# A hybrid gMLP and Mamba-2 layer on eight cores: the next block's v projection, LayerNorm and decay rows placed between the heads, and an opening with plain loads of Wv and h turned by matmuls

## The chip, the cores and the metric

The kernel runs on one Trainium2 chip, the same program on 8 cores. Each core takes one of the 8 prompt streams (4096 tokens) and 4 of the 32 sample streams (64 tokens each); no data passes between cores. The time is device microseconds of the slowest core.

Engines are named as in the profile: PE (TensorE, the matmuls), ACT (ScalarE), DVE (VectorE), POOL (GpSimd), SP (SyncE, which here issues nearly all DMAs; SPq is its queue).

## What is computed

```python
h = rms_norm(x, norm_in_w) @ w_in            # D_MODEL 1024 -> 5648 columns
u, v, g, z, xbc, dt_raw = split(h)           # 1024,1024,1024,1024,1536,16
vn = layer_norm(v, ln_w, ln_b)
mixed = einsum('hts,bcshd->bcthd', w_mask, vn) + bs      # 8 heads, chunks of 128
a_out = u * mixed * silu(g)
xbc = silu(causal_conv(xbc))                 # width 4, per channel
dt = softplus(dt_raw + dt_bias)
y = ssd_scan(xs, dt, a, B, C, h0) + d_skip * xs
b_out = rms_norm(y * silu(z), ssm_norm_w)
y = rms_norm(x + concat([a_out, b_out]) @ w_out, norm_f_w)
```

Returned are y for both kinds of stream, the final states, the last three rows ahead of the convolution, and vn of the sample streams.

## The kernel before, in words

All tensors of a core are cut along its 4352 tokens: 34 tiles of 128 tokens, in nine blocks (`NB`, index m) of four tiles, the last (m = 8, the sample streams) of two. A first phase runs over the nine blocks and leaves its results in DRAM; a second one, the scan, runs over the 34 tiles. Every wait is a semaphore written by hand, and the order on each engine is that of the code: nothing is reordered.

**Opening** (`sp_setup`, `pool_setup`, `pe_setup`, `dve_setup`, L294 to L425). SP loads four tiles of x and 15 constants, among them `Wst` and `Wss` (the mixing weights) and `lnbB`, a row of LayerNorm biases spread over 128 partitions. POOL asks for all weights of w_in through its own software queue, which turns f32 into bf16 on the way: `Wv`, `Wx`, `Wg`, `Wu` (L333 to L366), then `Wz` (L367) and the first half of w_out (`wod`, L368). PE turns the small constants with matmuls against an identity, DVE copies them out; `DVE_PRO` is the count that says that all of it is done.

**h.** ACT sums squares of x (`act_squares`), takes the reciprocal root (`act_rx`), DVE multiplies (`dve_h`, L458), SP stores the rows of h in DRAM (`hd`) and loads them back turned (`dma_start_transpose`, L476) as `xT`, 8 x 128 rows by 512 tokens. This is so for every block; the scan loads `xT` once more in the same way for z (`sp_xT`, L842).

**A block of the first phase** (`pe_project`, L491; with `act_project`, `dve_project`, `pool_project`, `sp_project`). First v: for each of four tiles 8 times two matmuls 512 wide and one 16 wide for dt (L523 to L525). DVE takes mean and variance from PSUM (`bn_stats`, L723), ACT the root (L623) and the normalised rows `xhat` (L630). In between stand the decay rows of the block before: `pe_actot`, `dve_decay`, `pe_agT`, `dve_split`. Then the eight heads h: 8 matmuls each for x, g and u (L506), and four small ones that mix `xhat` (L549). After the heads come four more x groups. The matmul results go through a ring of six half-size PSUM tiles (R0, R1, R2); MO holds the mixing product in two halves, dt and the decay sums. ACT reads x twice (L645, L653) and g once (L665); DVE runs the convolution as three dependent steps per x group (L750, with both inputs in SBUF), u times silu(g) (L777) and the mixing result (L784); ACT applies silu (L658); POOL multiplies the two branches (L819); SP stores. DVE also scales a part of w_out (`stb`, L772).

**The scan** (`pe_scan`, L1033, and its companions). It begins with the eight z groups of block 0 (`z_block`), and POOL, DVE and ACT finish block 8's decay rows inside it. In each pair of tiles SP loads a half block of the convolved rows, once plainly and once turned (L856, L857), rows of decays (L868) and, every fourth tile, `xT` (L842).

## Time and profile before

| | us |
|---|---|
| median of 3 runs | 1547.11 |
| lowest, highest | 1529.13, 1555.16 |
| span of the profiled execution, slowest core (6) | 1563.6 |
| span of the other cores in it | 1504.8 to 1547.5 |
| busy in that span: PE, DVE, ACT, POOL | 1246.8, 870.2, 750.5, 339.9 |

The profiled execution has no time of its own beside its span; 1563.6 us is taken for it, 1.1% over the median. All times of rows are counted from the first instruction of their core. A busy PE is counted from modelled ends of pipelined matmuls, so its share says less than the gaps between groups do.

### The profile page before, as it was taken

The page shows a single profiled execution, that of the slowest core. Times are in us where ns is not written, and L with a number is a line of the kernel's source. Part 1 is how long each engine was busy: PE and PEld are TensorE (multiplying, and loading weights), DVE is VectorE, ACT ScalarE, POOL GpSimd, SP SyncE. Part 2 cuts the span into 40 slices and gives each one's busy share as a digit, 9 for nine tenths or more (in the row PEclk, how much of TensorE's full clock was granted, in tenths as well). Part 3 has the DMA queues.
Part 4 walks back from the last instruction along what each step waited for, and adds up shares of the span by engine and source line. Part 5 has one row for each costly group of instructions (what it writes and reads, how often), then busy time and mean ns, then how long its engine had stood idle before and what let it go on. Part 6 is the DMA issues. An engine that isn't in the chain of part 4 may idle for free.

```text
span 1563.6 us, 23838 instructions; the slowest of 8 cores (1504.8 to 1563.6 us)
## 1 busy us (share of the span) xinstructions
PE 1246.8 (80%) x7246; PEld 623.0 (40%) x7246; DVE 870.2 (56%) x1404; ACT 750.5 (48%) x1330; POOL 339.9 (22%) x247
## 2 busy tenths in 40 slices
PE   0600089898989899898997899989999899998876
PEld 0500034343444444444445444444444444444443
DVE  0210048676777777767776556555655555555543
ACT  0020035554555554545454456565666566656533
POOL 5000002010101111111113113333343333333322
PEclk9955589998999999989997889999999999999998
DMA  6999991414151424232125664545445454545332
GB/s 118 158 190 57 31 257 60 140 61 137 62 144 63 138 73 131 77 95 75 45 80 122 167 179 105 142 117 140 130 137 151 131 131 122 126 113 140 112 95 95
DMA packets 251358, 181.62 MB, mean 116 GB/s; under 512 B 127409, under 2 KB 226625, under 8 KB 251170
## 3 DMA queue, kind: packets, MB, share of 16 engines
q1 hardware_dynamic: 232434, 166.43, 42.6%
q0 software_dynamic: 18800, 13.67, 8.3%
q8 instruction: 62, 1.02, 0.3%
q14 instruction: 62, 0.51, 0.1%
HBM read 104.31 MB, written 62.55 MB: 107 GB/s over the span
## 4 chain that ended last, share of the span: by engine, by line
PE 50%; SPq 11%; DVE 10%; another core or an unknown queue 8%; issue 7%; DMA 6%; ACT 5%; POOL 2%; DVEq 0%; ACTq 0%; POOLq 0%
PE R L506 21%; SPq L857 6%; PE MO L1136 5%; PE R L1049 5%; DVE acc L750 4%; PE MO L1144 3%; DMA yp<-XR 3%; POOL XR L1435 2%; SPq L296 2%; PE R L1069 2%; PE R L1070 2%; PE R L523 2%; PE R L524 2%; DMA Wv<-rd 2%
## 5 line engine op out<-in xcount | busy, mean ns | idle before, releaser
L750 DVE SCALAR_TENSOR_TENSOR acc<-raw,cst,acc 128x512 f32<-128x512 bf16 (+1 forms) x324 | 259.0, 806 | 103.2 <-ACT raw L653 68.3
L819 POOL TENSOR_TENSOR aTr<-mx,ug 128x512 bf16<-128x512 f32 (+1 forms) x72 | 85.6, 1189 | 595.0 <-DVE mx L784 585.7
L523 PE MATMUL R<-Wv,xT 128*128 128x512 bf16 x272 | 109.2, 401 | 126.6 <-DMA xT<-hd 126.6
L506 PE MATMUL R<-xT,Wx 128*128 128x512 bf16 (+1 forms) x864 | 197.9, 379 | 7.3 <-ACT raw L651 7.3
L1435 POOL TENSOR_TENSOR XR<-XR,nf_bc 128x1024 f32<-128x1024 f32 x34 | 79.8, 2348 | 406.5 <-ACT XR L1256 406.5
L1136 PE MATMUL MO<-Wo,aT 128*128 128x512 bf16 x544 | 140.6, 406 | 0.0
L1309 DVE TENSOR_TENSOR ye<-R,Et 128x512 f32<-128x512 f32 x68 | 47.0, 691 | 166.3 <-PE R L1107 166.3
L645 ACT ACTIVATE acc<-R,cst 128x512 f32<-128x512 f32 (+1 forms) x108 | 80.9, 750 | 117.1 <-PE R L506 116.6
L1225 ACT ACTIVATE Mt<-R 128x512 bf16<-128x512 f32 x136 | 79.0, 593 | 114.4 <-PE R L1070 113.0
L506 PE MATMUL R<-xT,Wg 128*128 128x512 bf16 (+1 forms) x576 | 132.3, 374 | 0.0
L506 PE MATMUL R<-xT,Wu 128*128 128x512 bf16 (+1 forms) x576 | 130.6, 370 | 0.0
L1144 PE MATMUL MO<-Wo,bT 128*128 128x512 bf16 x544 | 126.8, 387 | 0.0
L1049 PE MATMUL R<-xT,Wz 128*128 128x512 bf16 (+1 forms) x576 | 124.5, 370 | 0.9 <-ACT silz L1219 0.9
L506 PEld LDWEIGHTS R<-xT,Wx 128*128 128x128 bf16 x864 | 83.2, 101 | 87.6 <-issue 13.7
L524 PE MATMUL R<-Wv,xT 128*128 128x512 bf16 x272 | 109.7, 403 | 0.0
L723 DVE BATCH_NORM_STATS2 sA<-R 128x6 f32<-128x512 f32 x34 | 23.6, 695 | 135.8 <-PE R L524 135.8
L523 PEld LDWEIGHTS R<-Wv,xT 128*128 128x128 bf16 x272 | 28.1, 103 | 164.0 <-issue 136.8
L623 ACT ACTIVATE sA<-sA,cst 128x1 f32<-128x1 f32 x34 | 9.9, 292 | 168.1 <-DVE sA L725 168.0
L658 ACT ACTIVATE actb<-acc 128x512 bf16<-128x512 f32 (+1 forms) x108 | 65.3, 604 | 50.6 <-DVE acc L750 38.7
L506 PEld LDWEIGHTS R<-xT,Wg 128*128 128x128 bf16 x576 | 57.9, 101 | 63.8 <-issue 2.6
L506 PEld LDWEIGHTS R<-xT,Wu 128*128 128x128 bf16 x576 | 57.1, 99 | 61.9
L1049 PEld LDWEIGHTS R<-xT,Wz 128*128 128x128 bf16 x576 | 56.6, 99 | 60.3 <-issue 3.5
(219 smaller groups left out, 2125.0 us busy)
## 6 DMA issues: line engine op xcount, KB each, us to landing
XF<-xp SPq DMA_DIRECT2D x32, 512.0 KB, 3.9
XR<-xp SPq DMA_DIRECT2D x32, 512.0 KB, 3.8
yp<-XR SPq DMA_DIRECT2D x32, 512.0 KB, 2.8
actd<-actb SPq DMA_DIRECT2D x96, 128.0 KB, 1.7
hd<-hb SPq DMA_DIRECT2D x34, 256.0 KB, 2.3
aT<-atd SPq DMA_DIRECT2D x17, 512.0 KB, 5.8
atd<-aTr SPq DMA_DIRECT2D x64, 128.0 KB, 1.9
Wv<-actd SPq DMA_DIRECT2D x9, 768.0 KB, 6.0
```

The source lines that it names most:

```text
L506: ins = nc.tensor.matmul(ring[k % 6][:, 0:T], lhsT=W[:, kk, c * 128:(c + 1) * 128], rhs=X[:, kk, 0:T], start=(kk == 0), stop=(kk == 7))
L523: nc.tensor.matmul(va, lhsT=lh, rhs=Wv[:, kk, 0:512], start=(kk == 0), stop=(kk == 7))
L524: ins = nc.tensor.matmul(vb, lhsT=lh, rhs=Wv[:, kk, 512:1024], start=(kk == 0), stop=(kk == 7))
L645: nc.scalar.activation(out=acc[:, c % 3, 0:T], in_=P, func=AF.Identity, scale=cwb[:, c, 3:4], bias=cwb[:, c, 4:5])
L750: ins = nc.vector.scalar_tensor_tensor(out=A, in0=src, scalar=cwb[:, c, k:k + 1], in1=A, op0=ALU.mult, op1=ALU.add)
L819: aT_ready.inc(nc.gpsimd.tensor_tensor(out=aTr[h % 4][:, 0:T], in0=mx[:, h % 2, 0:T], in1=ug[h % 2][:, 0:T], op=ALU.mult))
L857: ld_half[s].inc(nc.sync.dma_start_transpose(out=xtok[s], in_=actd[m, 0:10, :, c0:c0 + 256].rearrange("c p t -> (c p) t")))
L1049: ins = nc.tensor.matmul(P[b][:, 0:T], lhsT=Wz[:, k, zb * 128:(zb + 1) * 128], rhs=X[:, k, 0:T], start=(k == 0), stop=(k == 7))
L1136: ins = nc.tensor.matmul(O[c], lhsT=aT[f % 2][:, k, 128 * r:128 * r + 128], rhs=Wo[:, k, c * 512:(c + 1) * 512], start=(k == 0), stop=(k = ...
L1144: ins = nc.tensor.matmul(O[c], lhsT=bT[t % 2][:, k, :], rhs=Wo[:, 8 + k, c * 512:(c + 1) * 512], start=(k == 0), stop=(k == 7))
L1225: L_ready.inc(nc.scalar.activation(out=Mt[t % 2][:, 512 * g:512 * g + 512], in_=R1[:, b * 512:b * 512 + 512], func=AF.Exp))
L1435: fin_ready.inc(nc.gpsimd.tensor_tensor(out=XR[(t - 2) % 3][:], in0=XR[(t - 2) % 3][:], in1=nf_bc[:], op=ALU.mult))
```

## The change

The first phase is made to roll. What block m+1 needs of v is computed while block m runs, one tile between the heads (`vslot`: after heads 1, 3, 4 and 5; for m = 0 after 2 to 5). All v tiles go through R2, from where ACT copies them as f32 to a new tile `VS` (`act_v`); DVE takes the statistics from `VS` (`dve_bn`); one cluster of small ACT instructions per block at head 6 does all roots, exponentials and logarithms (`act_cluster`); POOL writes the normalised rows (`normed`). The decay rows of block m are made in block m itself, in heads 0 and 1. The four last x groups stand inside heads 0, 2, 6 and 7 (`XS`, `CO`). The PSUM ring has four tiles in place of six, and the mixing product one half in place of two (`MIX`), so that the mix of head h waits for DVE's reading of head h-1. POOL takes over from DVE the rows of h (`hidden`, two instructions per tile, from tile 8 on) and the scaling of w_out (`scaled`).

In the opening SP loads Wv plainly as f32 into the space of Wg and Wu, and ACT casts it; the other weights are asked for after that. The h of tiles 0 to 7 is turned by PE (`pe_turn`) and copied by DVE, with no trip through DRAM. The order of the setup is new, `lnbB` is one row now, and the biases go through a row of column sums. `Wz` is loaded at head 6 of block 7 into the space of Wv, w_out's first half in block 1. `xT` of each block is stored as it is (`xtd`), and the scan loads it plainly. The z groups of block 0 are computed in block 8 (`ZS`), block 8's decay rows too. The space that the scan's first loads need is that of `VS` now, so `sp_half(0)` and `sp_rfl(0)` stand at the end of the first phase; `diagD` and `sel` are made at the start of the scan.

The core of the diff:

```diff
-        ring = [R0[:, 0:512], R0[:, 512:1024], R1[:, 0:512], R1[:, 512:1024], R2[:, 0:512], R2[:, 512:1024]]
+        ring = [R0[:, 0:512], R0[:, 512:1024], R1[:, 0:512], R1[:, 512:1024]]
+        MIX, DTP = MO[:, 0:512], MO[:, 512:576]
...
+        CO = [0, 8, 1, 2, 9, 3, 4, 5, 6, 10, 7, 11]
+        XS = [[0, 1], [2], [3, 4], [5], [6], [7], [8, 9], [10, 11]]
+        ZS = [[], [], [0], [1], [2], [3], [4, 5], [6, 7]]
...
+        VP = [[R2, R0, R1, R2], [R2, R2, R2, R2]]
+        TP = [[R2, R0, R1, R2], [R2, R2, R2, R2]]
+
+        def vslot(m):
+            return (2, 3, 4, 5) if m == 0 else (1, 3, 4, 5)
...
-            cload(lnbB[:], lnb.partition_broadcast(128))
-            sp.wait_ge(pool_pro, 1)
+            sp.wait_ge(pool_pro, mark["wss"])
             cload(Wss[0:64, :, 0:64], gws.rearrange("h t s -> t h s")[0:64, :, 0:64])
             cload(Wss[64:128, :, 64:128], gws.rearrange("h t s -> t h s")[0:64, :, 0:64])
+            for k in range(8):
+                ld_wv[k].inc(nc.sync.dma_start(out=Wvs[k], in_=w_in[k * 128:(k + 1) * 128, OV:OV + 1024]))
+                if k == 0:
+                    ld_wdt.inc(nc.sync.dma_start(out=Wdts, in_=w_in.rearrange("(k p) n -> p k n", p=128)[:, :, ODT:ODT + 16]))
+            for i in range(4):
+                sp.wait_ge(h0_ready, i + 1)
+                ld_x[i].inc(nc.sync.dma_start(out=XF[:, i, :], in_=xin(4 + i)))
...
-            for c in range(4, 6):
-                wload(ld_wx[c], Wx[:, :, c * 256:(c + 1) * 256], OX + c * 256, 256)
-            wload(ld_wz, Wz[:, :, :], OZ, 1024)
-            st_woa.inc(nc.gpsimd.dma_start(out=wod[0:8], in_=w_out[0:1024, :].rearrange("(k p) n -> k p n", p=128)))
...
+            pe_turn(0)
             pe.wait_ge(dve_pro, DVE_WMF)
+            pe_turn(1)
+            pe.wait_ge(dve_pro, DVE_WSS)
+            pe_turn(2)
+            pe.wait_ge(turn_ready, 1)
+            pe_turn(3)
...
+        def pe_turn(t):
+
+            pe.wait_ge(dve_pro, DVE_ID)
+            pe.wait_ge(h0_ready, t + 1)
+            P = TP[t // 4][t % 4]
+            for k in range(8):
+                ins = nc.tensor.matmul(P[:, k * 128:(k + 1) * 128], lhsT=hb[t % 2][:, k * 128:(k + 1) * 128], rhs=identB[:], start=True, stop=True)
+            turn_full.inc(ins)
+
+        def dve_turned(t):
+            m, i = t // 4, t % 4
+            dve.wait_ge(turn_full, t + 1)
+            turn_ready.inc(nc.vector.tensor_copy(out=xT[m][:, :, i * 128:(i + 1) * 128], in_=v3(TP[m][i][:], 128)))
+
...
+            dve_h(0)
+            dve_h(1)
+            dve_turned(0)
+            dve_h(2)
+            dve_turned(1)
+            dve_h(3)
+            dve_turned(2)
+            dve_turned(3)
...
+        def act_setup():
+            act.wait_ge(pool_pro, mark["eps"])
+            for i in range(4):
+                act_squares(0, i)
+            act_rx(0)
+            act.wait_ge(ld_const, LD_CONST)
+            act_pro.inc(nc.scalar.activation(out=a_bc, in_=a_bc, func=AF.Exp))
+            for k in range(8):
+                act.wait_ge(ld_wv[k], 16)
+                wv_ready.inc(nc.scalar.copy(out=Wv[:, k, 0:1024], in_=Wvs[k]))
+                if k == 0:
+                    act.wait_ge(ld_wdt, 16)
+                    wdt_ready.inc(nc.scalar.copy(out=Wv[:, :, 1024:1040], in_=Wdts))
...
+                    if M > 1:
+                        pe.wait_ge(ag_ready, M)
+                    pe.wait_ge(dtr_ready, M)
...
+                def z_first(zb):
+                    P = wait_ring()
+                    pe.wait_ge(ld_wz, 16)
+                    pe.wait_ge(ld_xT[1], 64)
...
+                        ins = nc.tensor.matmul(MIX[:, i * 128:(i + 1) * 128], lhsT=xhat[m % 2][:, i, h * 128:(h + 1) * 128], rhs=W[:, h, :],
+                                               start=True, stop=True)
...
+                    if len(XS[h]) == 2:
+                        block(Wx, CO[XS[h][1]], ld_wx[CO[XS[h][1]] // 2], x_full)
+                    if h == 0 and m > 0:
+                        pe_agT(m)
+                    if m + 1 < NB and h in vslot(m) and vslot(m).index(h) < ntil(m + 1):
+                        i = vslot(m).index(h)
+                        v_wait(m + 1, i)
+                        for kk in range(8):
+                            v_step(m + 1, i, kk, kk == 0)
+                    if m == 8:
+                        for zb in ZS[h]:
+                            z_first(zb)
...
+        def act_cluster(M, rx_of):
+
+            n = ntil(M)
+            w = 16 * n
+            act.wait_ge(dtr_ready, M + 1)
+            act.wait_ge(act_own, act_own.inc(nc.scalar.activation(out=sp1[:, 0:w], in_=sp1[:, 0:w], func=AF.Exp)))
+            sp_ready.inc(nc.scalar.activation(out=sp1[:, 0:w], in_=sp1[:, 0:w], func=AF.Ln, bias=1.0))
+            act.wait_ge(bn_ready, M + 1)
+            if M > 0:
+                act.wait_ge(*xh_done(M - 1))
+            act.wait_ge(act_own, act_own.inc(nc.scalar.activation(out=rv[:, 0:n], in_=mv[:, 0:n, 1], func=AF.Ln, bias=epsc)))
+            rv_ready.inc(nc.scalar.activation(out=rv[:, 0:n], in_=rv[:, 0:n], func=AF.Exp, scale=-0.5))
+            if rx_of is not None:
+                act_rx(rx_of)
+            act.wait_ge(dtc_ready, M + 1)
+            act.wait_ge(AG_ready, M)
+            lnd_ready.inc(nc.scalar.activation(out=lnd[:, 0:w], in_=dtc[:, 0:w], func=AF.Ln))
...
+        def act_v(M, i):
+            act.wait_ge(v_full, 4 * M + i + 1)
+            if M > 0:
+                act.wait_ge(*xh_done(M - 1))
+            vs_ready.inc(nc.scalar.copy(out=VS[:, i, :], in_=VP[min(M, 1)][i][:]))
...
+                    if h == 6 and m + 1 < NB:
+                        act_cluster(m + 1, m + 3 if 1 <= m and m + 3 < NB else None)
+                    if len(XS[h]) == 2:
+                        conv_in(h, 1)
+                        conv_out(p1)
+                    if m + 1 < NB and h in vslot(m) and vslot(m).index(h) < ntil(m + 1):
+                        act_v(m + 1, vslot(m).index(h))
...
-            ag_ready.inc(nc.vector.scalar_tensor_tensor(out=Vag[:, 0:T], in0=Vhi[:, 0:T], scalar=mh, in1=Vlo[:, 0:T], op0=ALU.mult, op1=ALU.add))
+            ag_ready.inc(nc.vector.scalar_tensor_tensor(out=Vag[:, 0:T], in0=Vhi[:, 0:T], scalar=mln, in1=P, op0=ALU.mult, op1=ALU.add))
...
+            dve.wait_ge(nb_ready, 1)
+            for i in range(4):
+                xh0_ready.inc(nc.vector.tensor_scalar(out=xhat[0][:, i, :], in0=VS[:, i, :], scalar1=rv[:, i:i + 1], scalar2=nb[:, i:i + 1],
+                                                      op0=ALU.mult, op1=ALU.add))
...
+                    if m + 1 < NB and h - 1 in vslot(m) and vslot(m).index(h - 1) < ntil(m + 1):
+                        i = vslot(m).index(h - 1)
+                        dve_bn(m + 1, i)
+                        if i == ntil(m + 1) - 1:
+                            dve_dt(m + 1)
+                    if (h == 0 and m > 0) or (h == 6 and m == 0):
+                        dve_decay(m)
+                    if h == 1 and m > 0:
+                        dve_split(m)
...
+            def hidden(t):
+                m, i = t // 4, t % 4
+                c = (m % 2) * 4 + i
+                pool.wait_ge(sq_done, t + 1)
+                pool.wait_ge(ld_nin, 16)
+                pool.wait_ge(hn_ready, hn_ready.inc(nc.gpsimd.tensor_tensor(out=XF[:, i, :], in0=XF[:, i, :], in1=nin_bc[:], op=ALU.mult)))
+                pool.wait_ge(rx_ready, m + 1)
+                u = t - 8
+                if u < 2:
+                    pool.wait_ge(turn_full, 8)
+                else:
+                    pool.wait_ge(st_h[u % 2], 16 * (u // 2))
+                h_ready.inc(nc.gpsimd.tensor_scalar(out=hb[t % 2][:], in0=XF[:, i, :], scalar1=rx[:, c:c + 1], scalar2=None, op0=ALU.mult))
+
+            def normed(M, i):
+                pool.wait_ge(nb_ready, M + 1)
+                pool.wait_ge(vs_ready, 4 * M + i + 1)
+                pool.wait_ge(mix_full, 8 * (M - 1))
+                xhat_ready.inc(nc.gpsimd.tensor_scalar(out=xhat[M % 2][:, i, :], in0=VS[:, i, :], scalar1=rv[:, i:i + 1], scalar2=nb[:, i:i + 1],
+                                                       op0=ALU.mult, op1=ALU.add))
...
+                    if m == 0 and h in (0, 2):
+                        c = 2 + h // 2
+                        wload(ld_wg[c], Wg, OG, c)
+                        wload(ld_wu[c], Wu, OU, c)
+                        wload(ld_wx[c], Wx, OX, c)
+                    if m == 0 and h == 3:
+                        wload(ld_wx[5], Wx, OX, 5)
...
+                    if m == 0 and h in (3, 4):
+                        hidden(8 + 2 * (h - 3))
+                        hidden(9 + 2 * (h - 3))
+                    if 1 <= m and m + 2 < NB and h < ntil(m + 2):
+                        hidden(4 * (m + 2) + h)
+                    if m < 8 and h in (3, 6):
+                        scaled(2 * m + (h == 6))
+                    if m == 1 and h in (5, 7):
+                        r = slice(512 * (h == 7), 512 * (h == 7) + 512)
+                        st_woa.inc(nc.gpsimd.dma_start(out=wod[4 * (h == 7):4 * (h == 7) + 4], in_=w_out[r, :].rearrange("(k p) n -> k p n", p=128)))
...
+                    if m + 1 < NB and h in (6, 7):
+                        for i in (2 * (h - 6), 2 * (h - 6) + 1):
+                            if i < ntil(m + 1):
+                                normed(m + 1, i)
...
+                    if m == 7 and h == 6:
+                        pool.wait_ge(v_full, 34)
+                        pool.wait_ge(dt_full, 9)
+                        ld_wz.inc(nc.gpsimd.dma_start(out=Wz, in_=w3[:, :, OZ:OZ + 1024]))
...
-            ld_xT[(m + 1) % 2].inc(nc.sync.dma_start_transpose(out=xT[(m + 1) % 2][:, :, 0:T], in_=hd[512 * m:512 * m + T, :]))
+                sp.wait_ge(z_full, 8 * (m - 1))
+            sp.wait_ge(st_xT, 16 * 9)
+            ld_xT[(m + 1) % 2].inc(nc.sync.dma_start(out=xT[(m + 1) % 2][:, :, 0:T], in_=xtd[m, :, :, 0:T]))
...
+                ld_xT[m % 2].inc(nc.sync.dma_start_transpose(out=xT[m % 2][:, :, 0:T], in_=hd[512 * m:512 * m + T, :]))
...
+                st_xT.inc(nc.sync.dma_start(out=xtd[m, :, :, 0:T], in_=xT[m % 2][:, :, 0:T]))
...
+                    if h == 0 and 1 <= m and m + 1 < NB:
+                        x_turned(m + 1)
+                    if h == 0 and m == 8:
+                        sp_xT(0)
...
+            for p in (11,):
+                st_c(8, p)
+            st_a(8, 7)
+            sp_half(0)
+            sp_rfl(0)
...
@@ -1162,8 +1489,6 @@
                 pe.wait_ge(h_done, h_add(n, 1))
                 turn(lambda j: hTf[buf][:, j * 128:(j + 1) * 128], fin_full, (ss_ready, n - 31 + 1))
 
-            for zb in range(8):
-                z_block(0, zb)
```

## Rows read from the trace of the kernel before

**Rows 1.** The spans of the slowest core and of core 7, with mean granted clock.

```profile
core 6: 1563.6 us, clock 0.905
core 7: 1505.4 us, clock 0.925
```

**Rows 2.** First v matmul of core 7: count, ns min/median/max, first and last start.

```profile
L523 PE MATMUL R<-Wv,xT x272: 376/376/608, 144.1 to 752.9; 128*128 128x512 bf16 x136
```

**Rows 3.** Timeline, opening: start us, us, engine, line, operation [idle before <-releaser].

```profile
13.04 19.45 SPq L296 DMA_DIRECT2D lnbB<-gmlp_ln_b  x1
...
48.74 0.55 POOL L368 DMA_DIRECT2D wod<-w_out  x1
...
51.04 0.57 PE L377 MATMUL MO<-identF,rows 16*128 16x16 f32 x2 [51.04 <-DMA Wss<-gmlp_ws]
...
65.38 1.23 DVE L406 COPY WmF<-R 128x1024 f32<-128x1024 f32 x1 [65.38 <-PE R L386]
...
76.09 1.23 DVE L425 COPY Cc<-R 128x1024 f32<-128x1024 f32 x1 [0.61 <-PE R L396]
...
105.78 91.84 SPq L476 DMA_TRANSPOSE xT<-hd  x1
...
202.54 0.59 PE L523 MATMUL R<-Wv,xT 128*128 128x512 bf16 x1 [126.55 <-DMA xT<-hd]
```

**Rows 4.** DMA issues by line: count, KB each, median us to landing.

```profile
Wx<-w_in POOLq DMA_DIRECT2D x6, 512.0 KB, 61.5
...
wod<-w_out POOLq DMA_DIRECT2D x1, 2048.0 KB, 151.4
```

**Rows 5.** Core 7, one stretch: busy us of PE, PEld, DVE, ACT, POOL, PEclk, DMA share, GB/s.

```profile
65.00:95.00 30.00, 21.16 (x102) 18.91 (x101) 9.93 (x21) 5.10 (x10) 0.16 (x1) 0.83 1.23 139
```

**Rows 6.** Windows of core 6, columns as in rows 5: block 2; block 8 to the scan.

```profile
378.47:455.05 76.58, 69.78 (x365) 33.29 (x364) 56.27 (x88) 40.91 (x74) 9.74 (x9) 0.96 0.35 101
...
825.29:887.00 61.71, 49.60 (x342) 34.72 (x339) 37.61 (x70) 22.95 (x65) 11.33 (x11) 0.86 0.51 120
```

**Rows 7.** The chain that ended last, in order of time: start us, us, what.

```profile
300.55 6.83 PE R L506 x24
...
359.05 1.94 PE MO L584 x8
...
385.56 5.18 PE R L506 x24
...
1008.63 5.66 SPq L857
```

**Rows 8.** Groups of instructions of block 3 (455 to 530 us): busy us, mean ns.

```profile
L750 DVE SCALAR_TENSOR_TENSOR acc<-raw,cst,acc 128x512 f32<-128x512 bf16 x36 | 30.1, 843 | 10.1 <-ACT raw L653 7.6
...
L784 DVE SCALAR_TENSOR_TENSOR mx<-MO,cst,Cc 128x512 f32<-128x512 f32 x8 | 5.9, 743 | 0.0
...
L458 DVE SCALAR_TENSOR_TENSOR hb<-XF,sA,nin_bc 128x1024 bf16<-128x1024 f32 x4 | 5.1, 1285 | 0.0
```

**Rows 9.** Timeline, GpSimd: a memset and products.

```profile
1.06 0.95 POOL L326 MEMSET Wss<- 128x1024 f32 x1 [0.36 <-POOLq L68]
...
824.68 2.34 POOL L812 TENSOR_TENSOR XF<-XF 128x1024 f32<-128x1024 f32 x1
```

**Rows 10.** Timeline, VectorE: triples of the convolution, with and without GpSimd beside them.

```profile
456.81 2.46 DVE L750 SCALAR_TENSOR_TENSOR acc<-raw,cst,acc 128x512 f32<-128x512 bf16 x3 [2.30 <-ACT raw L653]
...
460.45 3.16 DVE L750 SCALAR_TENSOR_TENSOR acc<-raw,cst,acc 128x512 f32<-128x512 bf16 x3
...
826.34 4.05 DVE L750 SCALAR_TENSOR_TENSOR acc<-raw,cst,acc 128x256 f32<-128x256 bf16 x3 [1.56 <-ACT raw L651]
```

**Rows 11.** Line 819 on GpSimd: count, ns min/median/max, first and last start.

```profile
L819 POOL TENSOR_TENSOR aTr<-mx,ug x72: 667/1156/1622, 231.0 to 858.7; 128x512 bf16<-128x512 f32 x64, 128x256 bf16<-128x256 f32 x8
```

**Rows 12.** Waits of PE in the scan (893 to 1500 us): us in total, times, longest.

```profile
PE R L1059 <- DMA VA<-agd: 17.4, 7, 3.7
PE R L1059 <- DMA Wv<-agd: 15.7, 7, 4.4
```

920 lines of the change are left out of this document (526 added, 394 removed).

## The prediction

> **What bounds the kernel now.** I read the cores first. They differ by 58 us in span [rows 1], and nothing in their code differs, so the question is where the difference arises. The first v matmul of each core answers: 144.1 us on core 7 [rows 2], 202.5 us on core 6 [rows 3]. That is 58.4 us, so all of it lies in the opening.
>
> The timeline of core 6's opening has three parts [rows 3]. PE waits until 51.0 us for the last constant, whose request stood behind the 19.45 us issue of `lnbB`. Turning the constants lasts until DVE copies Cc at 76.1. Then the turned load of h is issued at 105.8 and its issue alone takes 91.84 us; PE's first v matmul comes after 126.55 us of idleness. The DMA view says beside what it waits: the half of w_out, POOL's last request, at 48.7 [rows 3], lands 151.4 us later, that is at 200.1 [rows 4]. The turned load gets through when the software queue runs dry.
>
> From there the windows are taken at the start of each block's x matmuls. They begin in block 1 at 300.55 us and in block 8 at 825.29, and the scan follows at 887 [rows 6, 7]; the span less 887 leaves it 676.6. A block takes 76.6 us with PE busy 69.8, DVE 56.3, ACT 40.9, POOL 9.7 [rows 6]. Its own PE work is less than the period: three groups of 8 matmuls take 5.18 us [rows 7], 0.216 a matmul, so 28 groups are 28 x 1.727 = 48.4; mixes, each as long as one wide matmul, 8 x 0.216 = 1.7; v's 64 wide matmuls 13.8; decay rows 1.94 and some 0.4. That is 66.3, taken as 67 with the narrow dt matmuls. The other 9.6 us stand at the block's edge, where v, LayerNorm and the decay rows pass between DVE, ACT and PE, and where the first x groups run slow (6.83 in place of 5.18 us) [rows 7].
>
> **Part 1: the opening, up to block 1's x matmuls (300.55 before).** Nothing of the turned load, of `lnbB` or of the early weight traffic is left ahead of v. Constants: their floor is the time at which SP reached `lnbB`, 13.0 us, plus two issues and a landing, about 22; their ceiling is 51.0 [rows 3]. I take 28, near the floor, since `lnbB` and the software queue are gone. Turning them cost 51.0 to 65.4 before [rows 3] and stays: to 43, 3 more for the copies. Then the four tiles: four products of 1.28 and four copies of 1.23 (the size of the Cc copy [rows 3], 1.285 for the product [rows 8]) in one DVE row, 10 us, to 56; the column sums 3; the bias products 8.5 (they filled most of the 10.7 us from WmF to Cc [rows 3]) and Cc 1.2: 69 us, counted as 70. The cast of Wv, eight ACT copies, and its 4 MB hide behind this as long as Wv lands by 55. First v at 70, where 202.5 stood.
>
> Four v tiles are 13.8 us at full clock, more after an idle stretch, and need ACT's copies now; I count 20: x matmuls of block 0 at 90. Block 0 then has the 67 us of PE work, about 10 for its own statistics and the normalised rows, which nothing covers in head 0, and 8 in head 1, where the four turnings alternate with DVE's copies and the convolution: 85. Block 1 at 175. Its other supply is the weights. With the software queue alone a core moved 139 GB/s [rows 5], so a chunk of 0.5 MB is 3.8 us and the 14 chunks asked for from 50 on are 54 us: hidden. At the 61.5 us median landing of before [rows 4] they would not be; that is a rival. Part 1: 175, bounds 150 and 215.
>
> **Part 2: blocks 1 to 7 (524.7 us before).** If PE were all, a block would take 67. Two waits are added by the smaller buffers. The mix of head h waits for DVE's reading of head h-1; between them lie at least 5.2 us of PE work, against 1.5 for `ug` and `mx`, counted at 0.74 each [rows 8]. The ring of four frees u's tile four groups (6.9 us) later. Neither ends last as long as DVE keeps up, and that is the question.
>
> DVE's own work: 56.3 a block, less four `hb` of 1.285 and about 1.9 for `stb` and two of the split's operations (by their widths against `mx`), is 49.3 [rows 6, 8]. In it the convolution counts 36 x 843 ns; a triple alone is 2.46 us [rows 10], 0.75 a step with 0.1 between steps, so 3.3 us of it are already waiting, and 46 are bare. The gaps between dependent steps make about 5: 51.
>
> What it waits for is POOL. A triple of steps takes 2.46 us alone and 3.16 when POOL's product for the head (1.16 in the median, up to 1.62 [rows 11]) runs beside it; in block 8, half as wide, a triple took 4.05 us beside products of 2.34 [rows 9, 10]. So a convolution step and a POOL operation exclude each other. And POOL's work triples: `hidden` is a product of two f32 tiles, 2.34 us [rows 9], and a scaling. No row shows a one-input scaling on POOL; a memset of the same size takes 0.95 and the product 2.34, which bound it. I take 1.2, near the lower, since it reads one tensor and not two. Per block: 4 x (2.34 + 1.2) + 4 `normed` x 1.2 + 2 half ones x 0.7 + 8 x 1.15 for the head products [rows 11] + 0.6 = 30 us, 40 at the upper bound. Before, a head's product of 1.15 cost the next triple 0.70, six tenths. The same share of 30 is 18: 51 + 18 = 69, and with DVE's remaining waits at heads 6 and 7, where two convolutions, statistics and dt fall into 7 us of PE work, I take 71 a block. DVE then bounds the block by a little, and not PE. Seven blocks, less two v tiles in block 7 (7.3): 490.
>
> By the Trainium skill, "SBUF — State Buffer", section "Who interferes with whom", a VectorE instruction with two SBUF inputs and a GpSimd one that reads SBUF share one read interface, and the one that comes second blocks for the whole instruction. The trace agrees (4.05 us for a triple half as wide as the one of 2.46 [rows 10]). By that rule in its hardest form a block would be the sum of both engines, the second rival below.
>
> ACT gives up four `xhat` for four copies of like size. ACT's 41 of 71 us leave room; its cluster in head 6 waits for DVE's `dve_ln` and delays one x group, not PE. On SP stand one turned load, one store of xT and the zeros per block; the turned load is due 14 us after the block's start and lands some 10 after it.
>
> **Part 3: block 8 to the scan's first matmul (61.7 before).** Half-wide groups 25.3 us, eight z groups 13.8, decay rows 1.5. Before, 22 us of stalls lay in it, as the turned loads sat in SP's queue ahead of block 8's stores. Now `sp_half(0)` comes last: a turned issue of 5.7 us [rows 7], two small loads, the decays and a landing, 13.5 us in which PE stands. POOL's six operations for the sample rows precede its first product of block 8, and Wz is asked for about 15 us before it is read (2 MB at 139 GB/s are 15): 5 us. The loads of w_out's copy are issued some 5 us later against the scan's start, and its first reader may wait for them: 5. Sum 64, taken as 65.
>
> **Part 4: the scan (676.6 before).** The plain xT load frees SP's queue of a turned issue in every fourth tile. PE waits for half blocks 17.4 and 15.7 us in all, about the same behind a turned xT as elsewhere [rows 12], so little of that is on the path: 672.
>
> **Sum.** 175 + 490 + 65 + 672 = 1402 us on core 6, where the profiled execution had 1563.6 us. The gain of 161 is 125 in the opening, 35 in the blocks, 5 in the scan, and 3 lost in between. The median of before is 1547.11, lower by 16, since the opening's luck differs from run to run; the new sum holds no such term, so I leave it as it is: 1402.
>
> **The rivals.**
>
> *POOL hides.* Its operations fall into DVE's PSUM work (`ug`, `mx`, statistics, some 19 us) and its idle time, PE bounds every block: 67.1, and the opening 8 less: 1402 - 27 - 8 = 1367. For it: DVE has 20 us to spare at 71. Against: each head's product starts just as a convolution does. Chance 0.20.
>
> *POOL and DVE in series.* 53 + 30 = 83 us a block: 1402 + 84 = 1486. For it: block 8's triples [rows 10]. Against: the 0.70 of 1.15. Chance 0.12.
>
> *Weights bound block 0.* If the software queue runs at a third of 139 GB/s beside loads and stores, its 14 chunks need 162 us from 50 on, the last heads of block 0 start at 200, not at 160, and all is 40 us late: 1442. For it, rows 4; against, rows 5. Chance 0.12.
>
> *Slower.* POOL's scalings cost like a product (40 us) and every microsecond of POOL is added to DVE's: 53 + 40 = 93 a block, 7 x 22 = 154 more, and block 0 lengthens by 30: 1586. Place: DVE's convolutions in every block. It turns the result from 91 us a block on. Chance 0.03.
>
> **How the numbers follow.** Forecast 1402, chance 0.53; its own range, from part 1's 150 to 200 and blocks of 68 to 75, is 1372 to 1435. The range of 8 in 10 takes in the first and the third rival: 1355 to 1450. A measurement of this kernel tells about 2% from no change. Faster by over 2% (under 1516): 0.95; within 2%: 0.02; slower: 0.03.
>
> **What would show it.** First v near 70 us and alike on all cores; block 1's x matmuls near 175; a period near 71 with DVE's idle time before convolutions small and their mean above 900 ns; POOL's scalings near 1.2 us; a gap of PE near 13 us ahead of the scan. A period of 67 with PE never waiting would prove the first rival, one over 80 the second. First v past 100 us would make part 1 wrong; a scan of more than 690 us, part 4.

## The result and the profile after

The changed kernel takes 1475.4 us in the median (1472.6 to 1483.7), the kernel before 1547.1; the ratio is 0.959, 95% interval 0.954 to 0.964. It is faster by 4.1%, and 73 us slower than the 1402 forecast, outside its range. A few executions fell in a state in which the cores of one die run slower (1519 in e8, where the others took 1419 to 1436), and the times below are medians that leave them out.

By the stages of the forecast, on the slowest core of each profiled execution (core 6 before, core 4 after):

| stage | before | forecast | after | off by |
|---|---|---|---|---|
| up to block 1's x matmuls | 300.6 | 175 | 189.1 | +14 |
| blocks 1 to 7 | 524.7 | 490 | 514.3 | +24 |
| block 8 to the scan's first matmul | 61.7 | 65 | 67.8 | +3 |
| scan | 676.6 | 672 | 701.3 | +29 |
| sum | 1563.6 | 1402 | 1472.5 | +70 |

The opening gave 111 us where 125 were forecast. The blocks gave 10 and not 35, and the scan took back 25.

**The opening.** The chain of core 4 answers to [rows 3]; columns are start us, us, what:

```profile
10.64 15.97 SPq L337
26.66 9.77 DMA Wss<-gmlp_ws
...
74.66 1.23 DVE Cc L514
76.24 0.59 PE R L602
```

First v is at 76.2 here and at 66.7 in the median over the cores (64.9 to 77.2), where 144 to 202 stood. What is left of the spread is the landing of the constants: the last issue of `Wss` took 16.0 us on core 4 and 8.1 on core 0, its landing 9.8 and 5.5 more, so PE began at 36.6 and 24.3.

**The blocks.** PE's waits between block 0's decay sums and block 8's (us in total, times, longest):

```profile
PE R L602 <- DVE VagA L857: 21.5, 7, 4.6
PE R L714 <- DVE AG L846: 14.9, 6, 3.1
PE R L701 <- DVE VagA L857: 5.4, 1, 5.4
PE R L701 <- ACT VS L740: 1.2, 1, 1.2
PE R L630 <- DVE ug L944: 0.4, 1, 0.4
```

PE never waits for the mixing product (L667 stands in no row) and hardly for the ring (0.4 us at L630). It waits twice a block for the decay rows: before it turns them (L714), and before the first v tile of the next block (L602), which overwrites their PSUM. Block 3's start on PE, DVE and POOL (timelines: start us, us):

```profile
340.76 1.89 PE L630 MATMUL R<-xT,Wx 128*128 128x512 bf16 x8
345.28 1.51 PE L714 MATMUL R<-identF,AG 128*64 128x128 f32 x8 [2.63 <-DVE AG L846]
346.73 3.08 PE L630 MATMUL R<-xT,Wx 128*128 128x512 bf16 x8
...
356.30 0.58 PE L602 MATMUL R<-Wv,xT 128*128 128x512 bf16 x1 [2.82 <-DVE VagA L857]
...
342.49 0.23 DVE L842 COPY AG<-acu 128x128 f32<-128x128 f32 x1
342.63 0.22 DVE L845 TENSOR_TENSOR Gt<-lnd,acu 128x64 f32<-128x64 f32 x1
342.95 2.18 DVE L846 COPY AG<-Gt 128x128 f32<-128x128 f32 x1
...
349.49 5.06 DVE L916 SCALAR_TENSOR_TENSOR acc<-raw,cst,acc 128x512 f32<-128x512 bf16 x3
354.47 0.67 DVE L855 CAST VhiA<-R 64x512 bf16<-64x512 f32 x1
355.31 0.74 DVE L857 SCALAR_TENSOR_TENSOR VagA<-VhiA,cst,R 64x512 bf16<-64x512 bf16 x1 [0.17 <-DVE VhiA L855]
...
342.67 2.39 POOL L986 TENSOR_TENSOR XF<-XF,nin_bc 128x1024 f32<-128x1024 f32 x1 [0.21 <-issue]
345.35 3.29 POOL L993 TENSOR_SCALAR hb<-XF,sA 128x1024 bf16<-128x1024 f32 x1 [0.30 <-POOL XF L986]
```

Read them together. Two copies of one form, L842 and L846, take 0.23 and 2.18 us; the second begins while POOL's product of the rows of h runs, and ends as that ends. The triple ahead of the split takes 5.06 us and not 2.46. After each wait PE is slow for a while: the x group takes 3.08 us, not 1.89, and the first v matmuls 0.58, not 0.38.

**Block 8.** PE's waits from its x matmuls to the scan's first matmul:

```profile
PE R L1384 <- DMA VS<-agd: 11.4, 1, 11.4
PE R L714 <- DVE AG L846: 6.9, 1, 6.9
PE MO L667 <- DVE mx L951: 3.2, 1, 3.2
```

**The scan's start.** From the scan's first matmul to the first of w_out (out_a, L1463) PE took 25.2 us before (core 6) and 42.9 after (core 4); columns as in [rows 5]:

```profile
887.00:912.20 25.20, 21.78 (x113) 9.17 (x112) 12.41 (x29) 15.44 (x26) 4.64 (x3) 0.71 1.11 310
```

```profile
771.19:814.09 42.90, 22.96 (x109) 8.99 (x110) 9.77 (x17) 13.37 (x21) 9.42 (x5) 0.58 0.85 251
```

PE is busy for about as long in both; what grew is its idle time, from 3.4 to 19.9 us. PE's timeline in the second:

```profile
771.19 0.37 PE L1384 MATMUL R<-VS 128*128 128x128 bf16 x2 [11.42 <-DMA VS<-agd]
...
787.45 0.58 PE L1394 MATMUL R<-Rfl,VS 64*128 64x512 bf16 x1 [9.65 <-DMA Rfl<-rd]
...
810.35 0.58 PE L1394 MATMUL R<-VS,LG 64*128 64x512 bf16 x1 [7.70 <-DMA VS<-rd]
...
813.88 2.34 PE L1463 MATMUL MO<-Wo,aT 128*128 128x512 bf16 x5
```

The first wait is the one that was forecast (13.5). The other two are for decays, further down in SP's list, which now stands behind half block 0:

```profile
761.53 6.69 SPq L1096 DMA_TRANSPOSE VS<-actd  x1
...
775.00 7.21 SPq L1096 DMA_TRANSPOSE xtok<-actd  x1
...
783.33 0.88 SPq L1108 DMA_DIRECT2D Rfl<-rd  x2
784.26 0.42 SPq L1080 DMA_DIRECT2D xT<-xtd  x1
784.72 5.11 SPq L1774 DMA_DIRECT2D Wo<-wod  x4
789.88 6.57 SPq L1775 DMA_DIRECT2D nf_bc<-norm_f_w  x1
...
797.52 0.80 SPq L1108 DMA_DIRECT2D VS<-rd  x2
```

### The profile page after: what moved, and what is told of

The parts are those of the page before. It is cut to its first block, busy times and chain, and to the rows that moved or that the text cites. A ratio compares the mean times of both kernels' runs of the same rounds, so it can differ in the third digit from the quotient of the medians.

```text
span 1472.5 us, 23994 instructions; the slowest of 8 cores (1439.1 to 1472.5 us)
## 1 busy us (share of the span) xinstructions
PE 1253.6 (85%) x7272; PEld 623.8 (42%) x7272; DVE 882.9 (60%) x1336; ACT 739.4 (50%) x1276; POOL 556.4 (38%) x360
## 4 chain that ended last, share of the span: by engine, by line
PE 51%; SPq 12%; DVE 12%; issue 8%; DMA 7%; ACT 5%; POOL 2%; DVEq 0%; ACTq 0%; POOLq 0%
PE R L630 18%; SPq L1096 7%; DVE acc L916 6%; PE MO L1463 6%; PE R L602 4%; PE R L603 4%; PE R L1374 4%; PE MO L1471 3%; DMA yp<-XR 3%; DMA VS<-rd 2%; POOL XR L1759 2%; PE R L1395 2%; PE R L1394 2%; SPq L337 2%; ACT junkB L1575 1%
## 5 line engine op out<-in xcount | busy, mean ns | idle before, releaser
L916 DVE SCALAR_TENSOR_TENSOR acc<-raw,cst,acc 128x512 f32<-128x512 bf16 (+1 forms) x324 | 300.8, 932 | 88.5 <-ACT raw L770 51.2
L630 PE MATMUL R<-xT,Wx 128*128 128x512 bf16 (+1 forms) x864 | 200.7, 380 | 3.3 <-ACT raw L770 1.9
L1463 PE MATMUL MO<-Wo,aT 128*128 128x512 bf16 x544 | 143.1, 411 | 0.0
L630 PE MATMUL R<-xT,Wg 128*128 128x512 bf16 (+1 forms) x576 | 131.5, 372 | 0.0
L630 PE MATMUL R<-xT,Wu 128*128 128x512 bf16 (+1 forms) x576 | 130.7, 371 | 0.7 <-DVE ug L944 0.7
L602 PE MATMUL R<-Wv,xT 128*128 128x512 bf16 x272 | 109.1, 401 | 23.5 <-DVE VagA L857 21.5
L630 PEld LDWEIGHTS R<-xT,Wx 128*128 128x128 bf16 x864 | 82.4, 101 | 89.5 <-issue 15.9
L740 ACT COPY VS<-R 128x1024 f32<-128x1024 f32 x34 | 34.2, 1013 | 165.9 <-PE R L603 165.9
L1374 PE MATMUL R<-xT,Wv 128*128 128x512 bf16 (+1 forms) x512 | 110.5, 370 | 0.0
L1746 POOL TENSOR_TENSOR hTf<-hTf,cdp 128x1024 f32<-128x1024 f32 x32 | 67.2, 2099 | 48.9 <-ACT hTb L1563 48.9
L630 PEld LDWEIGHTS R<-xT,Wg 128*128 128x128 bf16 x576 | 57.0, 99 | 62.4 <-issue 2.0
L630 PEld LDWEIGHTS R<-xT,Wu 128*128 128x128 bf16 x576 | 56.5, 98 | 63.0 <-issue 3.3
L1463 PEld LDWEIGHTS MO<-Wo,aT 128*128 128x128 bf16 x544 | 54.5, 105 | 66.8 <-issue 20.0
L993 POOL TENSOR_SCALAR hb<-XF,sA 128x1024 bf16<-128x1024 f32 x26 | 77.1, 2964 | 13.7 <-ACT sA L555 7.5
```

What stands on the lines that cost most here:

```text
L602: nc.tensor.matmul(P[:, 0:512], lhsT=lh, rhs=Wv[:, kk, 0:512], start=(kk == 0), stop=(kk == 7))
L630: ins = nc.tensor.matmul(P[:, 0:T], lhsT=W[:, kk, c * 128:(c + 1) * 128], rhs=X[:, kk, 0:T], start=(kk == 0), stop=(kk == 7))
L916: ins = nc.vector.scalar_tensor_tensor(out=A, in0=src, scalar=cwb[:, c, k:k + 1], in1=A, op0=ALU.mult, op1=ALU.add)
L1374: ins = nc.tensor.matmul(P[b][:, 0:T], lhsT=Wz[:, k, zb * 128:(zb + 1) * 128], rhs=X[:, k, 0:T], start=(k == 0), stop=(k == 7))
L1463: ins = nc.tensor.matmul(O[c], lhsT=aT[f % 2][:, k, 128 * r:128 * r + 128], rhs=Wo[:, k, c * 512:(c + 1) * 512], start=(k == 0), stop=(k = ...
```

## The experiments

All start from the changed kernel. The table gives medians over the eight cores of each profiled execution, between marks that all of them have: first v matmul; the decay sums of block 0 and of block 8 (L701); the scan's first out_a matmul (L1463); the end. In the last column is the median time.

| | first v | sums 0 to 8 | sums 8 to out_a | out_a to end | time |
|---|---|---|---|---|---|
| changed | 66.7 | 535.6 | 107.9 | 653.4 | 1475.4 |
| c0, changed again | 67.0 | 535.8 | 108.2 | 656.9 | 1473.0 |
| e1 rows of h on DVE | 66.2 | 524.4 | 107.3 | 654.5 | 1454.4 |
| e2 scaling with two operations | 66.7 | 535.5 | 107.0 | 654.0 | 1471.7 |
| e3 half block 0 early | 66.6 | 535.8 | 99.2 | 653.0 | 1465.9 |
| e4 decay rows later | 66.6 | 509.2 | 105.8 | 654.9 | 1444.4 |
| e5 e3, other order at the scan | 66.0 | 535.2 | 90.9 | 660.6 | 1454.7 |
| e6 e4 and e1 | 71.3 | 499.1 | 105.4 | 656.3 | 1429.5 |
| e7 e4 and e5 | 66.8 | 509.6 | 89.1 | 649.3 | 1424.4 |
| e8 e1, e4, e5, set-up order | 67.2 | 498.9 | 86.6 | 659.6 | 1419.4 |
| e9 h turned first | 56.5 | 536.0 | 107.3 | 649.4 | 1461.9 |
| e10 Wx asked for early | 77.8 | 535.5 | 108.1 | 653.2 | 1483.7 |
| e11 e8 and e9 | 61.2 | 498.3 | 86.7 | 658.6 | 1403.0 |

The second and the third column move only where an edit touches their stage; the first also moves with the landing of the constants (71.3 in e6). On one kernel the second column differs between the cores by 1 to 5 us. The medians of the changed kernel and of c0 agree within 0.3 us in these three columns, so an edit's effect between the sums and up to out_a can be read to about 1 us. The column behind out_a scatters by 11 us with no edit that explains it, and by 17 to 26 between the cores of one execution; since the time is that of the slowest core, differences of less than some 10 us in the last column say little, and the prices below are those of the stages.

**e1, rows of h on DVE.** POOL's two instructions per tile are gone.

```diff
-                        hidden(8 + 2 * (h - 3))
-                        hidden(9 + 2 * (h - 3))
...
+            h_ready.inc(nc.vector.scalar_tensor_tensor(out=hb[t % 2][:], in0=XF[:, i, :], scalar=rx[:, c:c + 1], in1=nin_bc[:],
+                                                       op0=ALU.mult, op1=ALU.mult))
```

> The rows of h of blocks 2 to 8 are made by DVE again, one product of two factors per tile (1.29 us), where POOL took a product of 2.36 us and a scaling of 2.96 us. Theory 1 (GpSimd holds DVE up): the 2.33 us copy L842 and the 5.1 us triple that precede the split are long because GpSimd's instruction runs beside them; L842 falls to about 0.25 us, PE's two waits per block (3.1 for the decay rows, 3.2 for the split) lose about 3.5 us together although DVE has 5.1 us more to do: about 25 us faster than the changed kernel, near 1450. Theory 2 (order): DVE is late there because the chain stands behind a convolution that must end first, whatever GpSimd does; the added product of head 0 stands ahead of the split as well, so it costs 1.3 us a block: 1484.

Measured 1454.4, the sums 11 us closer together. Theory 1 holds for the turning and not for the split. PE's waits in the same stretch:

```profile
PE R L602 <- DVE VagA L857: 22.3, 6, 4.2
PE R L701 <- DVE VagA L857: 8.2, 1, 8.2
PE R L714 <- DVE AG L846: 4.5, 6, 1.0
```

The wait for `AG` falls from 14.9 to 4.5 and the copy L842 to 0.23 us in the median. The wait for the split stays: its triple is shorter, but the new product (1.28 us) stands ahead of it. In its stage e1 gave 11 of the 25 us expected.

**e2, scaling with two operations.**

```diff
-                h_ready.inc(nc.gpsimd.tensor_scalar(out=hb[t % 2][:], in0=XF[:, i, :], scalar1=rx[:, c:c + 1], scalar2=None, op0=ALU.mult))
+                h_ready.inc(nc.gpsimd.tensor_scalar(out=hb[t % 2][:], in0=XF[:, i, :], scalar1=rx[:, c:c + 1], scalar2=0.0, op0=ALU.mult, op1=ALU.add))
...
-                stb_ready.inc(nc.gpsimd.tensor_scalar(out=stb[:], in0=stg[:], scalar1=snw_pp[:, q // 2:q // 2 + 1], scalar2=None, op0=ALU.mult))
+                stb_ready.inc(nc.gpsimd.tensor_scalar(out=stb[:], in0=stg[:], scalar1=snw_pp[:, q // 2:q // 2 + 1], scalar2=0.0, op0=ALU.mult, op1=ALU.add))
```

> GpSimd's scalings of h and of w_out get a second operation (multiply, then add 0.0), the form in which its normalised rows are written; results are the same. Theory A (form): one operation takes GpSimd 2.96 us for 128x1024, two take 1.2 as for the normalised rows; the scalings fall to 1.2 us, GpSimd has 8.6 us less per block, the time falls by 5 to 15 us. Theory B (contention, or the bf16 output of this tile): the scalings stay at 2.8 to 3.0 us and the time stays within 3 us of 1475.

The form theory is right on the instruction. The rows by form, of the changed kernel and then of e2:

```profile
L993 POOL TENSOR_SCALAR hb<-XF,sA 128x1024 bf16<-128x1024 f32 x14 | 41.6, 2972 | 3.5 <-POOL XF L986 3.5
```

```profile
L993 POOL TENSOR_SCALAR hb<-XF,sA 128x1024 bf16<-128x1024 f32 x14 | 17.5, 1250 | 3.5 <-POOL XF L986 3.5
...
L1006 POOL TENSOR_SCALAR stb<-stg,cst 128x512 bf16<-128x512 f32 x7 | 6.1, 877 | 0.0
```

It is wrong on the time: the sums stay 535.5 apart. POOL's work was 8.5 us a block too long and this cost nothing; its product, which meets the copies of the decay rows, is as long as before. DVE gained nothing either. The window between the sums (core 4), to be held against the changed kernel's under e4:

```profile
158.00:693.00 535.00, 492.03 (x2575) 232.80 (x2574) 400.67 (x566) 269.05 (x465) 214.82 (x172) 0.96 0.40 117
```

POOL is busy for 55 us less (214.8 for 270.0), DVE for 2.4 less (400.7 for 403.1), and a convolution step takes 965 ns in the mean where it took 964.

**e4, the decay rows one head later.**

```diff
-            return (2, 3, 4, 5) if m == 0 else (1, 3, 4, 5)
+            return (2, 3, 4, 5)
...
-                    if h == 0 and m > 0:
+                    if h == 1 and m > 0:
                         pe_agT(m)
...
-                    if h == 1 and m > 0:
+                    if h == 2 and m > 0:
                         dve_split(m)
...
-                    if h == 2 and m > 0:
+                    if h == 3 and m > 0:
                         sp_ag(m)
```

> The turning of the decay rows moves from the end of head 0 to the end of head 1, the split from the start of head 1 to that of head 2, and the first v tile of the next block from head 1 to head 2 in every block (as in block 0). Nothing is added or left out. Theory 2 (order): PE's two waits, 6.3 us a block, are only a lack of slack in this chain; with a head (7 us) more both vanish and 7 x 6 = 40 us are won: 1435. Theory 1 in its hard form (DVE is the bound through GpSimd): DVE has no time to spare, the waits turn up before the mixing product or the ring instead, and less than 15 us are won: 1460 to 1475.

Measured 1444.4, the sums 26 us closer, with nothing removed from any engine. The order theory is right, and its 40 us are reached by two thirds. Both waits on the decay rows are gone from every block but the one at block 0's end (L701), and shorter ones show in their place, before the ring and the mixing product, where the rival theory looked for them:

```profile
PE R L630 <- ACT raw L770: 9.8, 6, 1.8
PE MO L667 <- DVE mx L951: 8.6, 5, 1.7
PE R L630 <- DVE ug L944: 8.0, 6, 1.6
PE R L701 <- DVE VagA L857: 5.5, 1, 5.5
PE R L701 <- ACT VS L740: 1.2, 1, 1.2
```

The waits add up to 33.1 us, where the changed kernel has 43.4: 10 us. The other 16 are TensorE's busy time, at another clock. The windows between the sums, of the changed kernel (core 4) and then of e4 (core 3), columns as in [rows 5]:

```profile
167.00:702.00 535.00, 492.79 (x2583) 233.61 (x2583) 403.09 (x566) 271.17 (x470) 270.01 (x174) 0.96 0.39 118
```

```profile
170.00:679.00 509.00, 477.23 (x2584) 228.01 (x2584) 420.24 (x566) 270.21 (x470) 278.45 (x174) 0.99 0.42 124
```

The same matmuls, 2583 and 2584, keep PE busy for 492.8 us at a granted clock of 0.96 and for 477.2 at 0.99. What fell is time at the lower of its two levels (1.2 and 2.4 GHz), behind the two waits of 2 to 5 us that stood in each block, as in the rows of block 3 above.

**e6, e4 and e1 together.**

> e4 and e1 together. e4 left PE some 4.5 us of short waits a block, on DVE's and ACT's reading of the ring and of the mixing product. If GpSimd's 30 us a block behind DVE's port are their cause, they shrink with 21 us less of it although DVE makes the rows: 10 to 15 us less than e4 between the decay sums of blocks 0 and 8 (509 us there), near 1432. If they are only the ring of four and the single mixing half, or DVE's own load, the 5.1 us more a block make it no better or worse than e4: 1444 to 1455.

Measured 1429.5, another 10 us between the sums. PE no longer waits for `mx` and only once, 0.3 us, for `ug`; the wait for the split is back with 3.5 us in five blocks. The window again:

```profile
170.00:668.00 498.00, 477.34 (x2586) 228.15 (x2586) 394.90 (x593) 270.98 (x470) 165.75 (x128) 0.99 0.43 126
```

POOL has 113 us less to do than in e4. DVE has 26 products more (1.28 each, 33 us) and yet is busy for 25 us less, so what left POOL had cost DVE 59 us, half of its own length. This half is a mean of two unlike things. e6 takes away POOL's products (26 of about 2.4 us, 62 in all) and its scalings (26 of about 3.0, 78), against some growth in what stays. Of the scalings e2 had taken 55 us away and DVE gained 2.4. So the time that the one-operation form adds costs DVE almost nothing, and the 59 us belong to the products and at most to the 1.25 us of each scaling that e2 left: an estimate of 0.6 us (56 of 95) to 0.9 (56 of 62) for each microsecond of these. No run parts the two.

**e3, half block 0 asked for at head 4 of block 8**, and not after its last store.

```diff
+                    if m == 8 and h == 4:
+                        sp_half(0)
+                        sp_rfl(0)
...
-            sp_half(0)
-            sp_rfl(0)
...
-            read_Q = [(xraw_ready, 108), (ug_ready, 72)]
+            read_Q = [(silz_ready, 8), (silz_ready, 8)]
```

> The scan's first half block and decay rows are asked for at head 4 of block 8 and not after its last store. If the 11.4 us in which PE waits for them, and the later place of all that follows in SP's queue (9.7 and 7.7 us of PE waits), are what the scan's start lost: first scan matmul about 10 us earlier, the second wait stays or shrinks, 10 to 20 us faster, near 1460. Rival: 8 us of issue inside block 8 hold back its stores, and with three buffers ACT and PE stall as long: no change, 1475. Second rival: the 4 MB copy of w_out is what bounds the start of the scan; it is asked for 10 us earlier too, so this would show as the same gain but with the last wait (7.7 us) unchanged.

The scan's first matmul and first out_a come 10 and 9 us earlier; the time, 1465.9, is 7 to 10 us under the changed kernel's two medians, at the low end of the 10 to 20 expected. The 11.4 us are gone, but in their place PE waits 8.2 us for DVE's set-up of the scan (rows and masks, made after the last store of block 8), then 2.9 and 6.4 for decays on the slowest core. Over the cores the wait for tile 1's decays, 6 to 10 us in the changed kernel, is 0 to 3: it came from the late half block 0. That for tile 2's, 7 to 9, is still 5 to 8: it did not.

**e5, e3 and another order behind it.**

```diff
-            sp_aT(0)
             sp_half(1)
             sp_rfl(1)
             sp_xT(1)
+            sp_rfl(2)
+            sp_aT(0)
             for c in range(4):
...
-            ld_nf.inc(nc.sync.dma_start(out=nf_bc[:], in_=nfw.partition_broadcast(128)))
```

> As e3 (first half block at head 4 of block 8), and behind it the scan's first requests in another order: half block 1, its decays, xT, the decays of tile 2, and only then the 4 MB of w_out (with its own semaphore for each half), the 6.6 us issue of nf_bc after tile 1's. If the late place of tile 2's decays behind 4 MB is what holds PE for 7.7 us: this wait goes, first out_a another 5 us earlier than in e3, total 5 to 8 us under e3. If the 4 MB themselves bound the start (they are needed 12 us after the decays): the wait moves from the decays to out_a (line of Wo) and the total equals e3 within 2 us.

Beside this, out_a waits for the first half of w_out only, and out_b for the second. First out_a is 8 us earlier than in e3 and 17 earlier than in c0, PE no longer waits for tile 2's decays, and out_a's matmul comes with no wait for w_out. So it was the place of tile 2's decays in the list that held PE. Ahead of them stood both the four issues of w_out (5.1 us in the changed kernel) and that of `nf_bc` (6.6 there, 0.4 in its new place); e5 moves both, and no run parts their shares. What remains ahead of the first decay:

```profile
762.53 0.58 PE L1396 MATMUL R<-VS 64*128 64x512 bf16 x1 [8.27 <-DVE NEGs L1698]
```

**e7, e4 and e5 together.**

> e4 and e5 together, two edits in different stages. If they are independent, the gains add: e4's 26 us between the decay sums of blocks 0 and 8 and e5's at the scan's start (9 to 14 us): 40 us under the changed kernel, near 1432. Rival: the first phase, 26 us shorter, ends earlier than its stores allow and the scan's start gives some of it back: only 30.

Measured 1424.4, 49 under c0. The two gains add: 26 between the sums, as in e4, and 19 behind them, where e5 had 17.

**e8, e1, e4, e5 and DVE's set-up reordered** (the first row buffer, its mask and tile 0's mask product ahead of the rest).

```diff
-            for b in range(2):
+            for b, (tri, NEG) in enumerate(((triF, NEG4), (triS, NEGs))):
                 nc.vector.memset(LG[b][0:32, :], 1.0)
...
+                if b == 0:
+                    rows_set.inc(ins)
+                    cb_mask(0)
```

> The edits of e1, e4 and e5 together, and VectorE's set-up of the scan in another order: the mask of tile 0 and one row buffer first, so that the first decay does not wait 8 us for the second buffer and the masks of the sample tiles. If the three stages are independent: e7's 1424, less the 11 us that e6 had under e4 between the decay sums of blocks 0 and 8, less 4 to 6 at the scan's start: near 1408. If DVE, loaded with 5.1 us more a block, is what the scan's start then waits for: 1415 to 1420.

Measured 1419.4, the ratio to before is 0.922 (0.906 to 0.937). Between the sums e6's 499 is there. The wait for the set-up only fell from 8.3 to 6.6 us, and the stage is 2 to 3 us shorter than e7's; that the list can't start before the last store has landed, whatever its order, is read from the code. The time lies in the rival's range (1415 to 1420), but not by the rival's reason: the scan's start did not get longer. The miss of 11 us stands for the most part in the column behind out_a, 659.6 where e7 has 649.3, which is open.

**e9, h turned ahead of the constants.** DVE's eight operations move ahead of its copies of the constants in the same way.

```diff
+            pe_turn(0)
+            pe_turn(1)
+            pe_turn(2)
+            pe.wait_ge(turn_ready, 1)
+            pe_turn(3)
             pe.wait_ge(pool_pro, mark["ident"])
             pe.wait_ge(ld_const, LD_CONST)
```

> In the opening alone: the four tiles of h are made and turned before the constants land, not after them; everything else as in the changed kernel. If the opening is a serial chain constants, mixing weights, h, column sums, biases: the 10 us of h leave it, first v at 55 to 58 us on most cores where 64 to 68 stood, and the time falls by 8 to 10: 1464. If PE's and DVE's own work behind the constants hides them: no change in first v.

First v at 56.5 in the median, 10 us earlier; time 1461.9. The constants and h had stood one behind the other in one chain.

**e10, three chunks of Wx asked for at the start.**

```diff
+            for c in (0, 4, 1):
+                wload(ld_wx[c], Wx, OX, c)
             step(nc.gpsimd.memset(epsc, EPS))
```

> Three chunks of Wx (1.5 MB) are asked for by the software queue at the very start, in place of 48 us on; nothing else moves. If the opening is short because that queue is quiet in it: the constants and Wv land later, first v moves from 66 to 75 or later (1.5 MB at 139 GB/s are 11 us) and the time rises by 5 to 10: 1480. If only the turned load through DRAM was held up by the queue, and plain loads are not: first v stays at 66, time within 3 us of 1473.

First v at 77.8, time 1483.7. On core 0 PE's first matmul, which waits for the last constant, is at 38.7 and not 24.3: the last `Wss` landed 18.7 us after its issue, where it took 5.5. So 1.5 MB on the software queue cost 14 us of constants and 11 of first v, and part of what makes the opening short is that this queue is quiet.

**e11, e8 and e9, the fastest version.**

> e8 and e9 together. Independent stages: e8 less e9's 8 to 10 us, near 1399. That would be the 1402 that was forecast for the change, got by four edits of order.

Measured 1403.0 (1396.7 to 1409.4), 0.906 of the kernel before (0.897 to 0.915), 72 us under the changed kernel. The stages behind the opening keep what they had gained alone; in the opening four cores begin v at 54 to 58, as in e9, and four still at 64 to 69. That it comes near the 1402 of the forecast is chance: it took edits that the forecast did not hold.

**c0, the changed kernel once more.**

> The changed kernel as it is, on the chip on which the next three run, as their measure. Every theory: 1465 to 1480.

1473.0: the changed kernel takes the same time on another chip. The kernel before did not. It took 1558 us in the median beside c0 (1549 to 1570), 1568 beside e1 to e4 and 1551 beside e8 to e11, so that c0 stands at 0.946 of it (0.938 to 0.955) and e2, in time the changed kernel again, at 0.941. What the change gives is 4.1% by the first comparison and up to 6% by these; the difference is the kernel before, whose cores leave the opening up to 58 us apart [rows 1, 2, 3].

## Why the prediction was right and wrong

**Part 1: right in its mechanism, 14 us short on the slowest core.** Constants at 28 were 24.3 on core 0 and 36.6 on core 4, first v at 70 was 66.7 in the median and 76.2 on core 4. Without these 9.5 us the stage would be 5 off: first v a little early, and block 0 95 us where I counted 85. In block 0 PE waits 6.6 us for turnings and rows of h, which I had priced at 8, and 5.4 at its end for the split of its decay rows, for which I had no term. Rival 3 (weights bound block 0) did not come: no wait for a weight shows in block 0. e10 shows what it feared, in the opening and not in block 0.

**Part 2: the step that failed is the price of the decay rows.** I counted them as 2.3 us of PE work and gave their chain no price: PE sums, DVE's copies, PE's turning, DVE's split, then a v tile that may not start before it. From the sums to the turning, and from there to the v tile, PE had about 7 us of other work each, and in DVE's order a convolution stood ahead of either step. e4 gives that chain 7 us more and the stretch shortens by 26, as much as the 24 by which part 2 was off. I had named two waits of the smaller buffers (mixing half, ring), neither of which ended last, and not this one, which the diff states (`pe.wait_ge(ag_ready, M)`).

I also had the wrong bound. DVE was to bound the block at 71 through POOL. It does not: e2 took 8.5 us a block off POOL without gain, for PE and for DVE. POOL's length mattered only where it met the two copies and one triple on the chain (e1, 11 us), and, once the order was mended, through the ring (e6, 10 us). The 490 of the sum is met by e4 (514 less 26 is 488), but not for the reason given.

Two sizes inside part 2. POOL's one-input scaling was bounded by 0.95 and 2.34 and took 2.97: its neighbours, a memset and a product, did not bound it. The share of POOL's time that DVE pays, 0.6, came out as 0.5 in e6, but one share for all of POOL's work was the wrong form: what the one-operation form adds to the scalings cost DVE next to nothing (e2), and the rest of what left in e6 0.6 to 0.9 of its length. Two sums of part 2 and of the range are also loose: with 0.1 us between dependent steps the twelve triples of a block hold 2.4 us of gaps, not 5, and 150 to 200 us with 68 to 75 a block add up to 1356 to 1455, not 1372 to 1435.

By the Trainium skill, "SBUF — State Buffer", section "Who interferes with whom", a copy of VectorE from SBUF to SBUF can also take the ports that it shares with GpSimd, and whoever starts first holds them for the whole instruction. The trace agrees: 0.23 and 2.18 us for one form of copy. I had applied the section to the convolution alone. The median of L842 is 2.3 us in the changed kernel and 0.23 in e1, which has no product of the rows of h on POOL.

**Part 3: the sum is right, in part by luck.** 67.8 for 65, and the gap of PE, 11.4 for 13.5, is the one I described. But the 5 us for `Wz` and the 5 for w_out's copy do not show: PE waits for neither here. In their place stand 6.9 us for block 8's decay rows, the chain of part 2 once more, and 3.2 for the mixing product.

**Part 4: the step that failed took the scan as unchanged behind its first matmul.** I booked the late half block 0 once, as a gap ahead of the scan. But the requests behind it in SP's queue are late too, and PE waits for two of them, 9.7 and 7.7 us. Of the 29 us missed, 18 stand between first matmul and first out_a, 5 are a gain from the plain xT load that did not come, and 7 a longer scan body on core 4. In the medians over the cores, e5 brings the first of these stretches from 42 to 35 us; the other 11 us that it gains are the gap ahead of the scan, which part 3 had counted. The longer body is open: the stretch from out_a to the end is 649 to 661 us in the medians of thirteen profiled executions whose kernels differ in it at most in its first 20 us, and 636 to 669 on single cores, so 651 and 658 may be no difference at all. That the cores now run closer in step and load turned rows at the same time is a guess that no run tested.

**The rivals.** "POOL and DVE in series" and "Slower" did not come: DVE is busy for three quarters of a block (57.9 of 75.1 us in block 1) and does not pay for all of POOL's time. "POOL hides" was nearer the mechanism than the forecast: PE bounds the block, and with e4 and e1 its waits are small. But it named no chain either. The loss of clock that the waits bring, 16 us between the sums, was in none of the cases.

## What to carry to other kernels

When work is moved between the stages of a loop, write down for each value that crosses engines more than once what stands ahead of it on every engine, and price it as a chain; engine totals do not show it, and here it was worth more than any engine's load. A short wait of TensorE can cost more than its length: here 10 us of waits and 16 at a lower clock went together. What one engine pays for another's work depended here on the instruction, so take one kind away at a time before you put a share on the whole. When a load becomes late, follow the whole list of its queue up to the first reader that has slack, and order it by who waits first, the big load last.
